# Where a hybrid decoder kernel puts one projection item, twelve filler products, a weight split and the first output products of its last scan

### What is the reference?

```python
def mamba_mixer(u, conv_state, ssm_state, in_w, conv_w, conv_b, dt_bias, A_log, d_skip, norm_w, out_w):
    proj = u @ in_w
    z, xbc, dt_raw = ...
    xpad = jnp.concatenate([conv_state, xbc], axis=1)
    acc = conv_b + xpad[:, 0:L] * conv_w[0]
    for k in range(1, CONV_K):
        acc = acc + xpad[:, k:k + L] * conv_w[k]
    xbc = jax.nn.silu(acc)
    ...
    y, h = ssd(xh, dt, A, Bm, Cm, ssm_state, math.gcd(L, SSD_CHUNK))
    y = y + xh * d_skip[:, None]
    y = y.reshape(b, L, D_INNER) * jax.nn.silu(z)
    yg = y.reshape(b, L, SSM_GROUPS, D_INNER // SSM_GROUPS)
    yg = yg * lax.rsqrt(jnp.mean(yg * yg, axis=-1, keepdims=True) + EPS)
    y = yg.reshape(b, L, D_INNER) * norm_w
    return y @ out_w, new_conv, h
```

### Which lines change?

It does four things. In the last group the second gate tile moves from unit 0 into the lead, ahead of the turn of the packed rows, and twelve products of the constant ones into an unused bank stand in its old place. In all groups VectorE splits the weight of the fifth column (f = 4) before it convolves the third (f = 2), not after. At the end of the last scan TensorE runs piece 1 with block 0 first, then turns rows, then piece 0 and piece 1 with block 1, and turns the last rows into bank 6 in place of bank 3. VectorE splits block 1 after the seventh output tile has been normed and before it gates the eighth, and splits of blocks 2 and 3 and piece 2 are put around the last norm.

```diff
+        COVER = 12
         def fill(g, u):
             if last:
-                return {0: [("z", g, 1)], 2: [("z", g, 2)], 4: [("z", g, 3)], 5: [("z", g, 4)], 6: [("z", g, 5)]}.get(u, [])
+                return {2: [("z", g, 2)], 4: [("z", g, 3)], 5: [("z", g, 4)], 6: [("z", g, 5)]}.get(u, [])
         def lead(g):
-            return columns + [("z", g, 0)] + ([("z", g, 1)] if g < NG - 1 else []) + [("x", g)]
+            return columns + [("z", g, 0), ("z", g, 1), ("x", g)]
+        def turn_bank(m):
+            return 6 if m == NG * NY - 1 else 3
@@ rest_tensor
+            pe.wait_ge(q["xt_ready"], NG * NU)
+            out_half(pe, 1, 0)
+            turn_y(NG * NY - 2)
+            out_half(pe, 0, 1).then_inc(q["piece_done"], 1)
+            pe.wait_ge(q["yT_ready"], NG * NY - 1)
+            out_half(pe, 1, 1).then_inc(q["piece_done"], 1)
+            turn_y(NG * NY - 1)
             for n, (t, x) in enumerate(PIECES):
+                if n < 2:
+                    continue
                 for j in range(2):
-                    if n == 0 and j == 0:
-                        continue
-                    if n == 1 and j == 0:
-                        turn_y(NG * NY - 2)
-                        pe.wait_ge(q["xt_ready"], NG * NU)
-                    if n == 1 and j == 1:
-                        turn_y(NG * NY - 1)
-                        pe.wait_ge(q["yT_ready"], NG * NY)
                     last = out_half(pe, n, j)
                 last.then_inc(q["piece_done"], 1)
                 if n == 3:
+                    pe.wait_ge(q["yT_ready"], NG * NY)
@@ ScalarE: units of the last scan
             for g in range(NG):
                 for it in lead(g):
-                    evacuate(it)
+                    if it != ("x", g):
+                        evacuate(it)
...
                 take_unit(n0)
+                evacuate(("x", g))
                 decay(n0)
...
+                    if g == NG - 1 and u == 6:
+                        piece_high(act, 1)
                     if g == NG - 1 and u == 7:
-                        piece_high(act, 1)
                         block_high(act, 1)
+                    if g == NG - 1 and u == 8:
+                        take_y(g * NY + NY - 2)
+                        block_high(act, 2)
...
                 if g == NG - 1:
-                    take_y(g * NY + NY - 2)
-                    block_high(act, 2)
+                    piece_high(act, 2)
+                    act.wait_ge(q["piece_low"], 3)
+                    block_high(act, 3)
                     take_y(g * NY + NY - 1)
@@ VectorE: columns
+                    if g and f == 2:
+                        low_x(n + 2)
                     if not (g and f == 0):
                         convolve(n)
...
                     if n == 2:
+                        low_x(n + 2)
                         softened()
-                    if (n >= 2 and g == 0 or f >= 2) and n + 2 < NG * CF:
+                    if f > 2 and n + 2 < NG * CF:
                         low_x(n + 2)
@@ VectorE: units of the last scan
+                        if u == 7:
+                            piece_low(dve, 1)
+                        if u == 8:
+                            block_low(dve, 1)
...
-                    if g == NG - 1 and u == 7:
-                        piece_low(dve, 1)
-                        block_low(dve, 1)
...
+            block_low(dve, 2, [0, 1])
             mean_y(NG * NY - 1)
             norm_y(NG * NY - 1)
-            block_low(dve, 2)
+            piece_low(dve, 2)
+            block_low(dve, 2, [2, 3])
+            block_low(dve, 3)
@@ TensorE
+            def keep_busy(count):
+                pe.wait_ge(q["yT_ready"], (NG - 1) * NY)
+                for x in range(count):
+                    pe.matmul(bank[:, 3, 0:P], ones[:, :], ones[:, :], start=True, stop=True)
...
                     for it in fill(g, u):
                         item(it)
+                    if u == 0 and g == NG - 1:
+                        keep_busy(COVER)
```

More of the change, by code:

```diff
@@ L1029, in rest_scalar @@
             for n in range(2 * NY):
-                if n > 1:
+                if n > 2:
                     piece_high(act, n)
-                if n == 2:
-                    act.wait_ge(q["piece_low"], 3)
-                    block_high(act, 3)
                 if n == 3:
@@ L1211, in rest_vector @@
             for n in range(2 * NY):
-                if n > 1:
+                if n > 2:
                     piece_low(dve, n)
-                if n == 2:
-                    block_low(dve, 3)
                 if n == 2 * NY - 1:
@@ L1689, in take_y @@
                     act.wait_ge(yT_stored[m % 2], 16 * (m // 2))
-                act.copy(yT[:, m % 2, :, 0:r], bank[:, 3, :].rearrange("p (f r) -> p f r", f=XF)[:, :, 0:r]).then_inc(q["yT_ready"], 1)
+                act.copy(yT[:, m % 2, :, 0:r], bank[:, turn_bank(m), :].rearrange("p (f r) -> p f r", f=XF)[:, :, 0:r]).then_inc(q["yT_ready"], 1)
             for g in range(NG):
                 for it in lead(g):
-                    evacuate(it)
+                    if it != ("x", g):
+                        evacuate(it)
                     if it == ("d", 1):
@@ L2174, in turn_y @@
                 need(pe, q["yT_ready"], m)
+                if m == NG * NY - 1:
+                    pe.wait_ge(q["taken"], NG * NY)
                 for f in range(XF):
-                    last = pe.transpose(bank[:, 3, f * P:f * P + r], y[0:r, m % 2, f * P:(f + 1) * P], ident[0:r, 0:r])
+                    last = pe.transpose(bank[:, turn_bank(m), f * P:f * P + r], y[0:r, m % 2, f * P:(f + 1) * P], ident[0:r, 0:r])
                 last.then_inc(q["yT_full"], 1)
+            def keep_busy(count):
+                pe.wait_ge(q["yT_ready"], (NG - 1) * NY)
+                for x in range(count):
+                    pe.matmul(bank[:, 3, 0:P], ones[:, :], ones[:, :], start=True, stop=True)
             for g in range(NG):
```

### What does the profiler show before the change?

How to read it: one execution, slowest core, us unless ns; L and a number is a source line. 1 busy time by engine, 2 the same in 40 slices (tenths; PEclk the granted TensorE clock), 3 DMA queues, 4 the chain that set the end, 5 groups by cost and what they waited for, 6 DMA issues and landing times.

```text
span 1175.3 us, 16139 instructions; the slowest of 8 cores (1155.8 to 1175.3 us)
## 1 busy us (share of the span) xinstructions
PE 1136.1 (97%) x6130; PEld 915.3 (78%) x6130; DVE 692.6 (59%) x1148; ACT 582.8 (50%) x1204; POOL 176.2 (15%) x176
## 2 busy tenths in 40 slices
PE   8999999999999999998998999999999999999988
PEld 8889778987789877987676788886777666669754
DVE  6587357973579745795278412144454579977623
ACT  6254675336754368443784311133344557765422
POOL 0100232002320023300243000000002124310000
PEclk9999999999999999999888888999999999999999
DMA  9113221512315113150628221253323355463210
GB/s 270 51 37 66 50 78 37 153 55 51 76 33 178 36 50 79 37 153 1 154 48 279 73 87 55 60 170 121 104 91 105 121 187 181 161 220 103 67 73 19
DMA packets 63631, 116.68 MB, mean 99 GB/s; under 512 B 25562, under 2 KB 47522, under 8 KB 59458
## 3 DMA queue, kind: packets, MB, share of 16 engines
q1 hardware_dynamic: 63554, 115.65, 32.4%
HBM read 102.27 MB, written 13.36 MB: 98 GB/s over the span
## 4 chain that ended last, share of the span: by engine, by line
PE 81%; DVE 8%; issue 4%; ACT 2%; DMA 2%; POOL 2%; SPq 0%; DVEq 0%; ACTq 0%; POOLq 0%
PE bank L567 12%; PE bank L568 11%; PE bank L569 11%; PE bank L2093 4%; PE bank L2095 4%; PE bank L2094 4%; PE bank L2116 4%; PE bank L2118 4%; PE bank L2117 4%; PE bank L2159 3%; PE bank L2169 3%; DVE xbc L1851 2%; PE bank L2155 2%; PE bank L859 2%; PE bank L971 2%
## 5 line engine op out<-in xcount | busy, mean ns | idle before, releaser
L2093 PE MATMUL bank<-uH,wxh 128*128 128x344 f32 x536 | 177.8, 332 | 10.0 <-DVE wxl L1758 7.4
L2094 PE MATMUL bank<-uL,wxh 128*128 128x344 f32 x536 | 172.5, 322 | 0.0
L2095 PE MATMUL bank<-uH,wxl 128*128 128x344 f32 x536 | 172.4, 322 | 0.0
L2093 PEld LDWEIGHTS bank<-uH,wxh 128*128 128x128 f32 x536 | 102.0, 190 | 14.4 <-issue 10.1
L2094 PEld LDWEIGHTS bank<-uL,wxh 128*128 128x128 f32 x536 | 101.9, 190 | 1.4 <-issue 1.4
L2095 PEld LDWEIGHTS bank<-uH,wxl 128*128 128x128 f32 x536 | 101.9, 190 | 0.0
L1851 DVE SCALAR_TENSOR_TENSOR xbc<-raw,cw,xbc 128x1035 f32<-128x1035 f32 x72 | 93.5, 1298 | 2.5
L558 DVE SCALAR_TENSOR_TENSOR wl<-wr,gk,wh 128x512 fp32r<-128x512 f32 x120 | 81.1, 747 | 9.2 <-ACT wh L547 8.8
L567 PE MATMUL bank<-wh,yh 128*128 128x512 f32 (+1 forms) x192 | 80.9, 421 | 1.9 <-DVE wl L555 0.8
L567 PE MATMUL bank<-wh,uqH 128*40 128x512 f32 (+1 forms) x200 | 80.5, 403 | 1.2 <-DVE uqL L515 1.2
L569 PE MATMUL bank<-wh,yl 128*128 128x512 f32 (+1 forms) x192 | 80.1, 417 | 0.0
(11 more groups left out here) (311 smaller groups left out, 2435.3 us busy)
## 6 DMA issues: line engine op xcount, KB each, us to landing
wr<-in_wblk SPq DMA_DIRECT2D x21, 2048.0 KB, 10.3
wx<-in_win SPq DMA_DIRECT2D x24, 512.0 KB, 5.6
mix<-scratch_acum SPq DMA_DIRECT2D x20, 512.0 KB, 4.5
wz<-in_wz SPq DMA_DIRECT2D x4, 2048.0 KB, 11.3
scratch_yT<-yT SPq DMA_DIRECT2D x20, 256.0 KB, 4.5
yin<-scratch_yT SPq DMA_DIRECT2D x10, 512.0 KB, 4.8
h<-in_xr SPq DMA_DIRECT2D x5, 512.0 KB, 5.8
scratch_h<-h SPq DMA_DIRECT2D x5, 512.0 KB
```

The lines of the kernel that those rows point to most:

```text
L2093: pe.matmul(to, wxh[:, n % 3, k, :], high, start=(k == 0), stop=False)
L2094: pe.matmul(to, wxh[:, n % 3, k, :], low, start=False, stop=False)
L2095: last = pe.matmul(to, wxl[:, n % 3, k, :], high, start=False, stop=(k == KT - 1))
```

### What were the times without the change?

| what | before |
|---|---|
| three timed runs | 1168.42, 1220.67, 1287.75 us |
| the profiled execution, its own time | 1177.1 us |
| its span on the slowest core (core 3) | 1175.3 us |
| spans of the eight cores | 1155.8 to 1175.3 us |
| mean granted TensorE clock, cores 0 to 7 | 0.989, 0.981, 0.963, 0.965, 0.989, 0.984, 0.984, 0.988 |
| TensorE busy, core 3 | 1136.1 us (97%) |
| VectorE, ScalarE, GpSimd busy, core 3 | 692.6, 582.8, 176.2 us |

### What was expected?

TensorE, busy without a gap except for short waits, was taken to bound the kernel where the change acts. Terms summing to 11 to 12 us, from about 1168 to 1177 us, led to 1159 us, range 1143 to 1200 us.

### Did it help?

Change in run time: -1.3%.

| what | before | after |
|---|---|---|
| timed runs of this comparison, us | 1168.42, 1171.53, 1220.67, 1287.75 | 1154.09, 1154.54, 1155.67, 1216.54 |
| median, us | 1196.1 | 1155.11 |
| ratio, with its 95% interval | | 0.987, 0.9835 to 0.9905 |
| span of the slowest core, profiled execution | 1175.3 | 1152.8 |
| spans of the eight cores | 1155.8 to 1175.3 | 1138.5 to 1152.8 |

The kernel is 1.3% faster, 14 to 15 us of 1168. Medians here contain executions in which several cores ran at a lower clock for long; the ratio leaves those out, so it and not the quotient of the medians is the size of the change.

What follows compares the result with a forecast made beforehand.

Steps and rivals of the forecast that it cites:

- Fifth column: TensorE's four waits of 1.9 us for a column weight's low part, 7.4 us in all: about 7 us gained.
- Second gate tile in the lead: Last group: the tile fills TensorE's 3.2 us wait for packed rows; ScalarE's decays start about 2 us later; 2 us gained.
- The products of ones: Ahead of unit 0: twelve products cost 3.6 us or less, probably ending before unit 0's decays are ready anyway.
- End of the scan: Waits for block 1 (0.8 us), normed rows (0.9 us) and last turned rows go, about 2.5 us together.
- The clock: Without the gap at 548 us some slow cores may keep their clock; called the open part.
- up to 10 us more: Further gain on the slowest core if some slow cores keep their clock without the gap.
- The 0.42 given to a gain over 2%: Chance of faster by over 2%, beside 0.49 for within 2% and 0.09 for slower by over 2%.
- The way to the other side: Fuller TensorE stretches draw longer low-clock spells on all cores, another 180 us or more, costing 30 us or more.
- The 1225 us: Time near which the kernel would end if fuller TensorE stretches drew longer low-clock spells.

### Why the prediction came near in its number and missed in three of its steps

The prediction was 1159 us: terms of 11 to 12 us under a basis of 1168 to 1177 us, and something for the clock. Measured were 1155.1 us and a ratio of 0.987, 14 to 15 us. The main cause of the gain is the one it put first: VectorE splits the fifth column's weight before it convolves the third column, so the four waits of TensorE, 1.86 us each and 7.4 us in all, are gone. With that part alone the kernel took 1160.9 us against 1168.4 us, 7.5 us less. With all of the change but that part it took 1162.0 us against 1154.5 us, again 7.5 us, or 6.6 us if the 0.9 us are taken off by which the kernel before stood higher beside it. (These are medians of executions with no core's mean clock under 0.975.)

The step that failed is the one on the clock, and two terms of the sum were mis-sized. That the number came so near is in part luck: the terms alone lead to between 1156 and 1166 us, the share for the clock did not come from the gap that it was laid to, and the gate tile's term was too small.

- **Fifth column, predicted 7 us: right.** With seven idle products put into each of the four gaps, and the order left as it was, the time was 1168.0 us against 1169.3 us. So of the 7.5 us about 1.3 are clock and the rest is the wait. VectorE caught up later, as argued from its idling: ahead of the fifth column's own convolution it idled 2.27 us before and 0.17 us after (core 7, last group).
- **Second gate tile in the lead, predicted 2 us: mis-sized.** The sum counted the 3.2 us gap, the tile and ScalarE's later start, all at one speed. But behind the gap the granted clock fell: it was 0.66 over the 15 us around unit 0 on core 7, groups of four turns took 1.07 instead of 0.60 us, and packed rows to unit 0 took 12.1 us. At full clock that stretch is 2.5 us and the tile's 5.6, 8.1 us, so 4.0 us of it were the clock, while the gap filled less the ones is only 3.2 - 2.9 = 0.3 us. In all, the part is worth 3.2 + 12.1 - 5.6 - 5.4 = 4.3 us on that core. On the other seven the stretch took 9.5 to 12.1 us before and 5.4 us after, which gives 1.7 to 4.3 us. Alone it gave a ratio of 0.9955, 5 us, with an interval that reaches past 1.
- **The products of ones, predicted to end before unit 0's decays are ready: right, by a little.** They took 2.9 us and ended 5.4 us behind the turn of the packed rows; the decays could be taken 6.0 us behind it, and were taken at 6.3 us, as unit 0's first product stands between. Without the ones the kernel took 1154.7 us instead of 1154.5 us. They are neither a cost nor a gain: the low clock that they avoid (turns of 0.66 instead of 1.12 us) pays for the time that they take.
- **End of the scan, predicted 2.5 us: mis-sized in the stretch.** The wait for block 1 was 2.4 to 2.5 us on the six cores at full clock, and 0.8 us and none on cores 3 and 2, whose clock was lowered there. The prediction summed core 3's 0.8 us; it named the 2.5 us of core 0 and did not use it. The stretch from the last state product to the first turn fell from 46.2 to 41.5 us on core 7, by 4.7 us. Alone, this part gave a ratio of 0.9976 with an interval over 1, so its worth for the whole kernel is open.
- **The clock, the step that "such a spell began around the gap at 548 us", so that some cores keep their clock once the gap is gone: failed.** On cores 2 and 3 of the profile before, the steady stretch at 0.81 began at 574 us, 22 and 25 us behind the end of that gap, with a clock of 1.00 right ahead of it. With only the fifth column changed and that gap in place no core was under 0.983 in four executions; with only the gap removed, half of ten executions had cores under 0.975. The long spells became rare where the waits for the fifth column were removed or filled (no core under 0.975 in 21 of 24 executions, against 33 of 73 with these waits). So they did go, but with another part of the change than the prediction laid them to, and the 13.9 us between 1168.4 and 1154.5 us hold nothing of them. Of 42 executions of the kernel before 25 had such a core, and their medians with all executions, 1172.8 and 1182.2 us, stand 4 and 13 us over those without; "up to 10 us more" was of the right order. The 0.42 given to a gain over 2% was still too much, and the first median of before, 1220.67 us, was no basis for a size.
- **The way to the other side, that fuller work draws longer spells, did not come.** TensorE is fuller after the change and its mean clock higher in the profile, 0.988 to 0.996 by core against 0.963 to 0.989. One of four executions after had the cores of a whole die at 0.906 to 0.937 (1216.54 us), but the kernel before had such ones too, 5 of 19. The 1225 us named for it also do not follow from its terms: 30 us on 1168 to 1177 us, less the 11 to 12 gained, give 1186 to 1196 us.

The parts, by the medians named above and each alone, are 7.5, 6.9 and 2.0 us, together 16.4 us; the three made together gave 14 to 15 us. How the second and third divide the remaining 7 us between them is not settled to better than about 2 us.

### What carries over to other kernels?

List TensorE's waits by what ends them, and look at VectorE's order just ahead of each: a short operation that TensorE needs next (a split of 1.2 us) should not stand behind a long one that TensorE needs only with the packed rows, some 30 us later (a convolution of 6 us). Price a gap with what the clock does behind it, by the duration of one and the same instruction on either side, and take that price from a core whose clock is undisturbed, since a slowed core hides the waits for the other engines. When the median of a few runs stands 4% over the lowest, base the forecast on the span of the profiled execution and not on that median.

### What did the runs show of the hardware?

**Long low spells on a pair of cores.** In four profiles, the one before among them, two neighbouring cores (2 and 3, or 4 and 5) stood at a granted clock of 0.81 for close to 160 us (158 to 161), except for short stretches at the level of 1.2 GHz, and then went back to 1.00. It is neither of the clock's two levels (1.2 and 2.4 GHz). It came in the middle of dense work and cost products: 828, where the core beside did 946 in 159 us. Both cores of the pair began within 0.5 us of each other. In three of the profiles (the gate tile's part alone, the end of the scan alone, the fifth column put back in the kernel after) the spell began 4.4 to 5.1 us after a wait of 1.86 us for a fifth column: waits that ended at 83, 230.6 and 518 us, spells from 88, 235 and 523 us. In the fourth, the kernel before, it did not: the last such wait on the two cores ended at 517.4 and 519.3 us, the spell began at 574 us.

Over the timed executions whose clocks are on record, kernels with the idle gaps of 1.86 us (before, two parts alone, the fifth column put back) had no core under a mean of 0.975 in 33 of 73. Kernels in which the gaps were removed or filled with products had none in 21 of 24. That the gaps make the spells more frequent is borne out most directly where they were only filled (10 of 12 against 7 of 23 beside it). They are neither needed for a spell nor enough for one, and what starts it stays open. In each of the three profiles the two cores ended the wait within 0.5 us of each other, but a common restart does not suffice: in the four profiles neighbouring pairs did so 15 further times without a spell.

The Trainium skill (TensorE: Matmul & The Clock Gate, Part 1) tells of a peak-current limiter that holds a whole die at 13/16 of the clock once three of its cores run dense products. The level agrees with the 0.81 of these windows. The extent agrees in some executions, as in one of the kernel before of 1298.05 us, in which cores 0 to 3 had a mean of 0.812 to 0.816 and cores 4 to 7 of 0.985 to 0.992. It does not agree in most: core 6 stood at 1.00 through the 159 us in which cores 4 and 5 of its die stood at 0.81, and in 54 of the 97 executions counted above all eight cores ran the same dense work with none under 0.975. Here the measurement decides.

**Short low stretches.** Behind a gap of 2 to 3 us of TensorE the same instruction often takes almost twice as long for a few us (turns of 1.07 against 0.60 us), which is the level of 1.2 GHz. The gap of 3.2 us ahead of the packed rows was followed by it on all eight cores of the profile before. It does not follow every gap: behind the waits of 1.86 us most cores showed no change, and filling all four of them brought 1.3 us.
